# Attention output projection: per pair of heads with the output stationary, halo tokens apart in fp32

## Chip, cores and metric
One Trainium2 chip, 8 cores. Each core works on 256 of the 2,048 tokens. The metric is the device time in microseconds of the slowest core.

## Reference
One decoder layer, cut to what bears on the change (16 heads of 64, 2 key/value heads, model width 1,024):

```python
out = jnp.einsum('bkgnqs,bnskd->bnqkgd', probs, vb).reshape(B, S, H * HD)
mix = out @ w_o                                                # (tokens, 1024) x (1024, 1024)
x = layer_norm(ALPHA * x + mix, ln1_g, ln1_b)
ple = (p @ ple_w) * jax.nn.sigmoid(x @ ple_gate_w + ple_gate_b)
h = causal_depthwise_conv(x @ w_up, conv_w, conv_b)            # width 3: needs the two tokens before
g, u = jnp.split(h, 2, axis=-1)
ffn = (jax.nn.gelu(g, approximate=True) * u) @ w_down
x = layer_norm(ALPHA * x + ffn + ple, ln2_g, ln2_b)
```

## The kernel before
Every core computes its 256 tokens and, for the convolution, the two tokens before them (the halo), so most matmuls move 258 columns. Each fp32 operand is split into a high and a low fp32r part, ScalarE making the high and VectorE or GpSimd the low one, and a product is three matmuls (high x high, high x low, low x high). Weights come in units of 128 x 1,024 in a fixed order through six raw and six split buffers; a raw buffer is loaded again once its low part is made, a split buffer is filled again once TensorE has used it. Attention runs over eight pairs of heads in a software pipeline; the halo's attention is a chain of its own beside the last pair. The output projection keeps a block of w_o stationary and moves the 258 attention outputs, so its result has features on partitions; it is added to x and turned back to rows by transposes, whose results the first layer norm reads. After the norm come the gates, and then the feed-forward part, about two thirds of the span.

Of the kernel before, what the change touches and what calls it, by code (L numbers as in the profile page):

```python
# [19 lines left out]
P = 128  # L20
# [22 lines left out]
LATE = 4  # L43
FIRST = ("k", "q0", "v")
ORDER = ([("e", t) for t in range(KT // 2)] + [("q", j) for j in range(1, PAIRS)] + [("p", 0)]
         + [("o", n) for n in range(KT)] + [("p", 1)] + [("g", k) for k in range(KT)] + [("ug", 0), ("uu", 0)]
# [7 lines left out]
WARM_START, WARM_LN1 = 16, 5  # L54
# [17 lines left out]
T_END = T_REAL + 1  # L72
# [6 lines left out]
Z_PARTS = [(0, 4), (4, 6), (6, 7), (7, 8)]  # L79
ZN_PARTS = [(0, 1), (1, 4), (4, 7), (7, 8)]  # L80
# [3 lines left out]
def low_on_vector(u):  # L84

    kind, i = ORDER[u]
    return (kind == "d" and 1 <= i < NF - LATE) or (kind in ("o", "g") and i % 2 == 1) or (kind, i) == ("ug", 0)

# [5 lines left out]
def build(nc, xT, pT_in, w_first, w_q, w_o, w_ple, w_gate, w_up, w_down, columns, tables, halo_tables, sinks,  # L94
# [5 lines left out]
    with ExitStack() as ctx:  # L100
# [37 lines left out]
        oh, ol, zn, gate = share([("oh", [P, PAIRS, NQ], F32R), ("ol", [P, PAIRS, NQ], F32R)],  # L138
# [24 lines left out]
        ho = new("ho", [P, KV * HD])  # L163
        hsink, hm, hbias, hsmx, hesink, hden, hrden = (
# [10 lines left out]
        def sem(name):  # L175
# [25 lines left out]
        z_ok, z_turned, z_read, ln1_ok, zn_ve, zn_act = sem("z_ok"), sem("z_turned"), sem("z_read"), sem("ln1_ok"), sem("zn_ve"), \  # L201
            sem("zn_act")
# [16 lines left out]
        B_K, B_H, B_HS = B_PT[0], 0, (0, 6)  # L219
        B_O, B_X1, B_PLE, B_HALO = (0, 1), (1, 2), ((1, 1), (2, 3)), 3  # L220
# [5 lines left out]
        def z_rows(b, n, end=None):  # L226

            end = end or n + 1
            if n == KT - 1:
                return bank[B_O[0]][:, b * P:(b + 1) * P]  # L230
            return bank[rows_bank(b, n // 4)][:, n % 4 * P:(n % 4 + end - n) * P]

# [10 lines left out]
        def early_part(u, i):  # L243

            width = len(FIRST) * P if ORDER[u][0] == "e" else HALF
            return slice(i * width, (i + 1) * width)

# [18 lines left out]
        def _(sp):  # L266
            def load(u):
                kind, i = ORDER[u]
                if RAW <= u < RAW + EARLY:
                    sp.wait_ge(early_lo, 2 * (u - RAW + 1))  # L270
                elif u >= RAW:
                    sp.wait_ge(*low_done(u - RAW))
                sp.dma_start(raw[u % RAW][:, :], weights[kind](i)).then_inc(raw_in[u % RAW], 16)
# [32 lines left out]
            for row, to in ((ln1_g, g1_b), (ln1_b, b1_b), (gate_b, gate_bb)):  # L306
                sp.dma_start(to[:, :], row[0, :].partition_broadcast(P)).then_inc(rows1_in, 16)
            for u in range(UNIT["o", 0], UNIT["ug", 1]):
                load(u)
# [12 lines left out]
        def _(pe):  # L322
# [5 lines left out]
            def stationary(u, o, x, x_ready=None):  # L328
# [3 lines left out]
                for k in range(KT):  # L332
                    if x_ready == o_lo and k == PAIRS - 1:
                        pe.wait_ge(o_lo, PAIRS)
# [60 lines left out]
            def turn_prob(j):  # L395

                for b in range(TB):
                    pe.wait_ge(exps_ok, j * TB + b + 1)
                    if j >= 1:
                        pe.wait_ge(probT_ok[b], j)  # L400
# [6 lines left out]
            def weigh_v(j):  # L407
# [4 lines left out]
                if j == PAIRS - 2:  # L412
                    pe.wait_ge(h_read, 1)
# [18 lines left out]
            def halo_scores():  # L432
                pe.wait_ge(hq_ok, 1)
                pe.wait_ge(o_lo, PAIRS - 3)
# [31 lines left out]
            def embed(i, b, k):  # L466
# [5 lines left out]
                if k == 0 and (i, b) != (0, 0):  # L472
                    pe.wait_ge(ple_ok, 1 if i == 0 else 2)
# [6 lines left out]
            def keep_warm(n):  # L480

                for _ in range(n):
                    pe.matmul(bank[B_O[1]][:, 0:P], ones[:, :], ones[:, :], start=True, stop=True, skip_group_check=True)

            def project_o(n):

                if n == 0:
                    pe.wait_ge(h_lo, 1)
                    pe.wait_ge(o_lo, PAIRS - 1)
                if n == 1:  # L490
                    pe.wait_ge(ple_ok, TB)
                if n >= 2:
                    pe.wait_ge(z_ok, n - 1)
                stationary(UNIT["o", n], bank[B_O[n % 2]][:, 0:NQ], tokens(os_, 0, NQ), o_lo)

            def turn_z(n):

                pe.wait_ge(z_ok, n + 1)
                if n == Z_PARTS[1][1]:
                    pe.wait_ge(z_read, 2)  # L500
                for b in range(TB):
                    last = pe.transpose(z_rows(b, n), x_raw[:, n, NK - TOK + b * P:NK - TOK + (b + 1) * P], ident[:, :])  # L502
                last.then_inc(z_turned, 1)
# [119 lines left out]

            halo_scores()
            scores(PAIRS - 1)
# [4 lines left out]
            halo_turn_prob()  # L630
            embed(0, 1, 1)
            halo_weigh_v()
            weigh_v(PAIRS - 1)
            halo_turn_o()
            turn_rden(PAIRS - 1)


            for n in range(KT):
                project_o(n)
                if n >= 1:  # L640
                    turn_z(n - 1)
            embed(1, 0, 0)
            turn_z(KT - 1)
            embed(1, 0, 1)
            for k in range(2):
                embed(1, 1, k)
# [4 lines left out]
            for k in range(KT):  # L651
# [3 lines left out]
                if k == 0:  # L655
                    pe.wait_ge(ple_ok, 2 * TB)
# [15 lines left out]
        def _(sc):  # L672
# [52 lines left out]
            def o_high(j):  # L725
                sc.wait_ge(o_ok, j + 1)
                copy(oh[:, j, HALO:NQ], bank[B_PV[j % 2]][:, 0:TOK]).then_inc(o_hi, 1)
# [31 lines left out]
            for j in range(PAIRS):  # L759
# [9 lines left out]
                else:  # L769
                    halo_exps()  # L770
                    prob_out(PAIRS - 1)
# [5 lines left out]
                else:  # L777
                    high("o", j + 2 - PAIRS)
# [7 lines left out]
            sc.wait_ge(h_oT, 1)  # L786
            copy(oh[:, :, 0:HALO], bank[B_H][:, 0:HR].rearrange("p (t j) -> p j t", t=HALO)).then_inc(h_hi, 1)
# [3 lines left out]
            for n in range(2, KT):  # L791
                high("o", n)
            high("p", 1)
            for k in range(3):
                high("g", k)
            ple_out(1, 0)


            sc.wait_ge(ln1_ok, 1)
            def normalise_z(part):  # L800
                n, end = ZN_PARTS[part]
                if part == len(ZN_PARTS) - 1:
                    sc.wait_ge(zn_ve, part + 1)
                sc.activation(zn[:, 1, n * P:end * P], z_rows(1, n, end), ACT.Identity, scale=rstd[:, 1, :],
                              bias=shift[:, 1, :]).then_inc(zn_act, 1)

            normalise_z(0)
            normalise_z(1)
            ple_out(1, 1)
            for k in range(KT):  # L810
                sc.wait_ge(x1_sum, k + 1)
                copy(x1h[:, k, HALO:NQ], bank[B_X1[k % 2]][:, 0:TOK]).then_inc(x1_hi, 1)
                if k in (0, 1):
                    normalise_z(k + 2)
# [48 lines left out]
        def _(ve):  # L863
# [59 lines left out]
            def low_o(j):  # L923
                ve.wait_ge(o_hi, j + 1)
                ve.tensor_tensor(ol[:, j, HALO:NQ], bank[B_PV[j % 2]][:, 0:TOK], f32(oh[:, j, HALO:NQ]),
# [23 lines left out]
            for j in range(PAIRS):  # L949
                if j >= 2:  # L950
                    divide_o(j - 2)
                if j >= 1:
                    prob_out(j - 1)
                if j == PAIRS - 1:
# [6 lines left out]
                logits(j)  # L961
# [13 lines left out]
                if j == PAIRS - 1:  # L975
# [5 lines left out]
                    ve.wait_ge(h_turned, 1)  # L981
                    ve.tensor_copy(hprobT[:, :, :].rearrange("p h r -> p (h r)"), bank[B_H][:, 0:KV * HR])
                    ve.tensor_copy(hprobT_first[0:HALO, :, :].rearrange("p h r -> p (h r)"),
                                   bank[B_H][0:HALO, KV * HR:2 * KV * HR]).then_inc(h_probT, 1)
                    prob_out(PAIRS - 1)
                inverse(j)
            ve.wait_ge(h_exp, 1)
# [3 lines left out]
            own()  # L991
# [4 lines left out]
            divide_o(PAIRS - 2)  # L996
            low_o(PAIRS - 2)
            ve.wait_ge(h_hi, 1)
            ve.tensor_tensor(ol[:, :, 0:HALO], bank[B_H][:, 0:HR].rearrange("p (t j) -> p j t", t=HALO),
                             f32(oh[:, :, 0:HALO]), ALU.subtract).then_inc(h_lo, 1)  # L1000
            divide_o(PAIRS - 1)
            low_o(PAIRS - 1)
            low("o", 1)

            def ln_stats(b, part, src):
                return ve.bn_stats(stats[:, b, part, :], src)

            def ln1_stats(first, end):

                for b in range(TB):  # L1010
                    for n in range(first, end):
                        last = ln_stats(b, n, z_rows(b, n))
                return last
# [321 lines left out]
```

## Time and profile before

| | |
|---|---|
| time, median of 3 (lowest to highest) | 329.68 us (328.74 to 342.57) |
| time of the profiled execution | 329.38 us |
| its span on the slowest core (all cores) | 327.6 us (324.8 to 327.6) |
| granted TensorE clock of the slowest core | 0.987 |
| TensorE busy | 314.9 us, 96% |
| VectorE, ScalarE, GpSimd busy | 66%, 56%, 59% |
| DMA, share of 16 engines | 52.9%, 55.19 MB |
| low part of a unit of weights (GpSimd, mean) | 2,556 to 2,947 ns |

The times are those of the slowest core. The span is that of the profiled execution on its slowest core; the busy share of TensorE is an average over stages, and of a stage the timeline tells more.

### The profile page before, as it was taken

What the parts mean: (1) busy time and instruction counts of PE and PEld (TensorE: products, weight loads), DVE (VectorE), ACT (ScalarE), POOL (GpSimd) and SP (SyncE); (2) the same over time, 40 slices, a digit from 0 to 9 for tenths busy, and PEclk for the clock granted to TensorE, in tenths of its full rate; (3) what the DMA queues carried; (4) which work ended last, traced back from release to release, by engine and by line L of the source; (5) the groups of instructions that cost most, each with busy time, mean ns of one, the idle gap of its engine ahead of it and who ended that gap; (6) DMA issues with size and microseconds to landing.
All of it is one profiled execution on the core that took longest, in us unless ns stands there. A gap on an engine that the chain in (4) does not pass through costs nothing.

```text
span 327.6 us, 5932 instructions; the slowest of 8 cores (324.8 to 327.6 us)
## 1 busy us (share of the span) xinstructions
PE 314.9 (96%) x2245; PEld 288.3 (88%) x2245; DVE 214.9 (66%) x398; ACT 182.0 (56%) x344; POOL 191.9 (59%) x100
## 2 busy tenths in 40 slices
PE   8699999999999999999999999999999999999991
PEld 8698888867999788999999999999999999999981
DVE  2546666765996655457665597688679668644465
ACT  4447887788530733895555555555555555556400
POOL 1005535413963341999997777776666666698800
PEclk9789999999999999999999999999999999999998
DMA  7996931212839068656666555555555555582003
GB/s 176 288 328 188 270 120 64 72 58 68 255 131 283 37 123 327 190 173 180 207 181 196 199 182 173 192 174 175 189 178 184 195 192 195 192 249 74 0 2 128
DMA packets 17196, 55.57 MB, mean 170 GB/s; under 512 B 2304, under 2 KB 3472, under 8 KB 17168
## 3 DMA queue, kind: packets, MB, share of 16 engines
q1 hardware_dynamic: 17168, 55.19, 52.9%
q8 instruction: 18, 0.29, 0.4%
q14 instruction: 10, 0.08, 0.1%
HBM read 54.13 MB, written 1.05 MB: 168 GB/s over the span
## 4 chain that ended last, share of the span: by engine, by line
PE 87%; ACT 4%; DVE 3%; DMA 2%; issue 1%; POOL 1%; SPq 1%; DVEq 1%; ACTq 0%
PE bank L324 27%; PE bank L325 26%; PE bank L326 26%; DMA raw<-w_first 2%; PE bank L381 2%; PE bank L403 2%; PE bank L419 2%; ACT prob L695 1%; POOL w5l L1190 1%; PE bank L538 1%; PE bank L502 1%; PE bank L427 1%; PE bank L519 1%; DVE prob L898 1%; DVEq L866 0%
## 5 line engine op out<-in xcount | busy, mean ns | idle before, releaser
L838 ACT ACTIVATE tap<-bank,cols 128x256 f32<-128x256 f32 x44 | 25.0, 568 | 67.2 <-PE bank L326 67.2
L1190 POOL TENSOR_TENSOR w5l<-raw,w5h 128x1024 fp32r<-128x1024 f32 x13 | 38.3, 2947 | 27.0 <-ACT w5h L674 26.9
L1125 DVE SCALAR_TENSOR_TENSOR tap<-bank,cols,tap 128x256 f32<-128x256 f32 x44 | 21.2, 483 | 43.9 <-ACT tap L838 43.4
L1190 POOL TENSOR_TENSOR w1l<-raw,w1h 128x1024 fp32r<-128x1024 f32 x13 | 33.2, 2556 | 25.5 <-ACT w1h L674 25.5
L1190 POOL TENSOR_TENSOR w4l<-raw,w4h 128x1024 fp32r<-128x1024 f32 x13 | 33.2, 2556 | 17.4 <-ACT w4h L674 17.3
L1190 POOL TENSOR_TENSOR w2l<-raw,w2h 128x1024 fp32r<-128x1024 f32 x14 | 41.0, 2929 | 4.1 <-ACT w2h L674 4.1
L326 PE MATMUL bank<-x1h,w5l 128*128 128x258 f32 x88 | 25.0, 284 | 0.0
L872 DVE TENSOR_TENSOR w0l<-raw,w0h 128x1024 fp32r<-128x1024 f32 x10 | 24.9, 2489 | 0.0
L324 PE MATMUL bank<-x1h,w5h 128*128 128x258 f32 x88 | 24.9, 282 | 0.0
L325 PE MATMUL bank<-x1l,w5h 128*128 128x258 f32 x88 | 24.8, 282 | 0.0
L1127 DVE SCALAR_TENSOR_TENSOR bank<-bank,cols,tap 128x256 f32<-128x256 f32 x44 | 21.7, 493 | 3.3
L324 PE MATMUL bank<-x1h,w2h 128*128 128x258 f32 x80 | 22.7, 283 | 0.0
L326 PE MATMUL bank<-x1h,w4l 128*128 128x258 f32 x80 | 22.7, 283 | 0.0
L326 PE MATMUL bank<-x1h,w1l 128*128 128x258 f32 x80 | 22.6, 283 | 0.0
L325 PE MATMUL bank<-x1l,w4h 128*128 128x258 f32 x80 | 22.6, 283 | 0.0
L324 PE MATMUL bank<-x1h,w1h 128*128 128x258 f32 x80 | 22.6, 282 | 0.0
L325 PE MATMUL bank<-x1l,w2h 128*128 128x258 f32 x80 | 22.6, 282 | 0.0
L324 PE MATMUL bank<-x1h,w4h 128*128 128x258 f32 x80 | 22.5, 282 | 0.0
L325 PE MATMUL bank<-x1l,w1h 128*128 128x258 f32 x80 | 22.5, 282 | 0.0
L326 PE MATMUL bank<-x1h,w2l 128*128 128x258 f32 x80 | 22.4, 280 | 0.0
L872 DVE TENSOR_TENSOR w3l<-raw,w3h 128x1024 fp32r<-128x1024 f32 x9 | 22.0, 2450 | 0.0
L695 ACT ACTIVATE prob<-prob,negm 128x256 f32<-128x256 f32 x32 | 15.9, 499 | 9.8 <-DVE negm L898 9.8
(337 smaller groups left out, 1093.7 us busy)
## 6 DMA issues: line engine op xcount, KB each, us to landing
raw<-w_up SPq DMA_DIRECT2D x44, 512.0 KB, 5.0
raw<-w_down SPq DMA_DIRECT2D x22, 512.0 KB, 4.4
raw<-w_o SPq DMA_DIRECT2D x8, 512.0 KB, 3.3
raw<-w_gate SPq DMA_DIRECT2D x8, 512.0 KB, 5.3
raw<-w_q SPq DMA_DIRECT2D x6, 512.0 KB, 9.9
raw<-w_first SPq DMA_DIRECT2D x3, 384.0 KB, 8.8
raw<-w_ple SPq DMA_DIRECT2D x2, 512.0 KB, 5.0
g_b<-ln_g SPq DMA_DIRECT2D x2, 512.0 KB, 7.5
```

The lines of the kernel that those rows point to most:

```text
L324: pe.matmul(o, a[0], b[0], start=start, stop=False, skip_group_check=True)
L325: pe.matmul(o, a[0], b[1], start=False, stop=False, skip_group_check=True)
L326: return pe.matmul(o, a[1], b[0], start=False, stop=stop, skip_group_check=True)
L381: last = pe.matmul(bank[B_QK[h]][:, b * 2 * P:(b + 1) * 2 * P], qs[a][h * HD:(h + 1) * HD, j, HALO + b * P:HALO + (b + 1) * P], ks[e][h * ...
L403: last = pe.transpose(bank[B_PT[b]][:, (2 * kt + h) * P:(2 * kt + h + 1) * P], prob[:, b, h, kt * P:(kt + 1) * P], ident[:, :])
L419: last = pe.matmul(bank[B_PV[j % 2]][h * HD:(h + 1) * HD, first:end], v[:, t, h * HD:(h + 1) * HD], probT[:, slots, h, :], start=t == 1, s ...
L695: last = sc.activation(prob[:, b, h, :], prob[:, b, h, :], ACT.Exp, scale=-1.0, bias=negm[:, j % 2, b, h:h + 1], accum_out=den[:, j % 2, b ...
L838: sc.activation(tap[a][:, :], up_bank(kind, f)[:, HALO:NQ], ACT.Identity, scale=cols[:, c + 2:c + 3], bias=cols[:, c + 3:c + 4]).then_inc( ...
L872: ve.tensor_tensor(w[1][:, :], raw[u % RAW][:, :], f32(w[0][:, :]), ALU.subtract).then_inc(w_lo_ve, 1)
L1125: ve.scalar_tensor_tensor(tap[a][:, :], src[:, 1:1 + TOK], cols[:, c + 1:c + 2], tap[a][:, :], ALU.mult, ALU.add)
L1127: return ve.scalar_tensor_tensor(src[:, 0:TOK], src[:, 0:TOK], cols[:, c:c + 1], tap[a][:, :], ALU.mult, ALU.add)
L1190: gp.tensor_tensor(w[1][:, :], raw[u % RAW][:, :], f32(w[0][:, :]), ALU.subtract).then_inc(w_lo_gp, 1)
```

## The change
The output projection now goes by pairs of heads: a block of 128 tokens of one pair's attention output is stationary, 512 columns of w_o move, and the result has tokens on partitions, in four PSUM banks that accumulate over the eight pairs. The first four pairs are projected into the first half of the columns, then into the second; the last four follow block by block. The layer norm reads these banks, with x loaded once more as rows (1 MB). The two halo tokens leave the fp32r projection: plain fp32 matmuls move the raw weights, 512 columns at a time, past 32 stationary columns, into four groups of 32 partitions of one bank, which eight small matmuls later add up and turn. Raw w_o buffers are loaded again only after these have read them. The halo's attention steps move in between the first pairs. The diff, cut to its core:

```diff
+O_FIRST = 4
 FIRST = ("k", "q0", "v")
 ORDER = ([("e", t) for t in range(KT // 2)] + [("q", j) for j in range(1, PAIRS)] + [("p", 0)]
-         + [("o", n) for n in range(KT)] + [("p", 1)] + [("g", k) for k in range(KT)] + [("ug", 0), ("uu", 0)]
+         + [("o", j) for j in range(PAIRS)] + [("p", 1)] + [("g", k) for k in range(KT)] + [("ug", 0), ("uu", 0)]
...
-WARM_START, WARM_LN1 = 16, 5
+WARM_START, WARM_LN1 = 16, 2
...
-        oh, ol, zn, gate = share([("oh", [P, PAIRS, NQ], F32R), ("ol", [P, PAIRS, NQ], F32R)],
+        oh, ol, zn, gate = share([("oh", [P, PAIRS, TOK], F32R), ("ol", [P, PAIRS, TOK], F32R)],
...
-        B_K, B_H, B_HS = B_PT[0], 0, (0, 6)
-        B_O, B_X1, B_PLE, B_HALO = (0, 1), (1, 2), ((1, 1), (2, 3)), 3
+        B_K, B_H, B_HS = B_PT[0], 0, (0, B_PT[1])
+        B_WARM, B_X1, B_PLE, B_HALO = 1, (1, 2), ((1, 1), (2, 0)), 3
...
+                elif u >= RAW and ORDER[u - RAW][0] == "o":
+                    sp.wait_ge(halo_used, 1 + ORDER[u - RAW][1] // O_FIRST)
...
+            for b in range(TB):
+                sp.dma_start(x_tok[:, b, :], x_rows[b]).then_inc(x_tok_in, 16)
...
-            def project_o(n):
-
-                if n == 0:
-                    pe.wait_ge(h_lo, 1)
-                    pe.wait_ge(o_lo, PAIRS - 1)
-                if n == 1:
-                    pe.wait_ge(ple_ok, TB)
-                if n >= 2:
-                    pe.wait_ge(z_ok, n - 1)
-                stationary(UNIT["o", n], bank[B_O[n % 2]][:, 0:NQ], tokens(os_, 0, NQ), o_lo)
-
-            def turn_z(n):
-
-                pe.wait_ge(z_ok, n + 1)
-                if n == Z_PARTS[1][1]:
-                    pe.wait_ge(z_read, 2)
-                for b in range(TB):
-                    last = pe.transpose(z_rows(b, n), x_raw[:, n, NK - TOK + b * P:NK - TOK + (b + 1) * P], ident[:, :])
-                last.then_inc(z_turned, 1)
+
+            def project_o(j, b, half, last_use):
+
+                u = UNIT["o", j]
+                pe.wait_ge(*low_done(u))
+                pe.wait_ge(o_lo, PAIRS if half or j >= O_FIRST else j + 1)
+                w = split[u % SPLIT]
+                last = mm3(bank[rows_bank(b, half)][:, :], [os_[i][:, j, b * P:(b + 1) * P] for i in range(2)],
+                           [w[i][:, half * HALF:(half + 1) * HALF] for i in range(2)], j == 0, j == PAIRS - 1)
+                if last_use:
+                    last.then_inc(w_used, 1)
+                return last
+
+            def project_halo(first, end):
+
+                pe.wait_ge(h_lo, 1)
+                for j in range(first, end):
+                    w = raw_of(UNIT["o", j])
+                    for half in range(2):
+                        g = (j % 2 * 2 + half) * 32
+                        last = pe.matmul(bank[B_HALO][g:g + 32, :], hoT[:, j, :], w[:, half * HALF:(half + 1) * HALF],
+                                         start=j < 2, stop=j >= PAIRS - 2, skip_group_check=True)
+                last.then_inc(halo_used, 1)
+
+            def turn_halo():
+
+                pe.wait_ge(hsum_ok, 1)
+                for k in range(KT):
+                    sel = T_SEL + k // 4 * HALO
+                    last = pe.matmul(halo_sums()[:, k, :], hsum[:, k % 4 * P:(k % 4 + 1) * P], table[:, sel:sel + HALO],
+                                     start=True, stop=True, skip_group_check=True)
+                last.then_inc(hz_turned, 1)
...
+            scores(PAIRS - 1)
             halo_scores()
-            scores(PAIRS - 1)
             embed(0, 1, 0)
             weigh_v(PAIRS - 2)
             turn_rden(PAIRS - 2)
             turn_prob(PAIRS - 1)
-            halo_turn_prob()
             embed(0, 1, 1)
-            halo_weigh_v()
             weigh_v(PAIRS - 1)
-            halo_turn_o()
-            turn_rden(PAIRS - 1)
-
-
-            for n in range(KT):
-                project_o(n)
-                if n >= 1:
-                    turn_z(n - 1)
+
+            for j in range(O_FIRST):
+                for b in range(TB):
+                    project_o(j, b, 0, False)
+                if j == 0:
+                    halo_turn_prob()
+                    turn_rden(PAIRS - 1)
+                elif j == 1:
+                    halo_weigh_v()
+                elif j == 2:
+                    halo_turn_o()
+            project_halo(0, O_FIRST)
+            for j in range(O_FIRST):
+                for b in range(TB):
+                    project_o(j, b, 1, b == TB - 1)
+            for b in range(TB):
+                for half in range(2):
+                    if (b, half) == (TB - 1, 1):
+                        project_halo(O_FIRST, PAIRS)
+                    for j in range(O_FIRST, PAIRS):
+                        last = project_o(j, b, half, (b, half) == (TB - 1, 1))
+                    if (b, half) != (TB - 1, 1):
+                        last.then_inc(o_ps, 1)
             embed(1, 0, 0)
-            turn_z(KT - 1)
             embed(1, 0, 1)
+            turn_halo()
             for k in range(2):
                 embed(1, 1, k)
             keep_warm(WARM_LN1)
...
+            for n in range(2, 3):
+                high("o", n)
             rden_out(PAIRS - 1)
             o_high(PAIRS - 1)
             ple_out(0, 1)
-            for n in range(2, KT):
+            high("o", 3)
+            sc.wait_ge(h_oT, 1)
+            copy(hoT[:, :, 0:HALO], bank[B_H][:, 0:HR].rearrange("p (t j) -> p j t", t=HALO)).then_inc(h_lo, 1)
+            for n in range(4, PAIRS):
                 high("o", n)
             high("p", 1)
-            for k in range(3):
-                high("g", k)
-            ple_out(1, 0)
-
-
+            high("g", 0)
+
+
+            sc.wait_ge(*used("o", PAIRS - 1))
             sc.wait_ge(ln1_ok, 1)
             def normalise_z(part):
                 n, end = ZN_PARTS[part]
-                if part == len(ZN_PARTS) - 1:
-                    sc.wait_ge(zn_ve, part + 1)
-                sc.activation(zn[:, 1, n * P:end * P], z_rows(1, n, end), ACT.Identity, scale=rstd[:, 1, :],
-                              bias=shift[:, 1, :]).then_inc(zn_act, 1)
-
-            normalise_z(0)
-            normalise_z(1)
+                sc.activation(zn[:, 0, n * P:end * P], z_rows(0, n, end), ACT.Identity, scale=rstd[:, 0, :],
+                              bias=shift[:, 0, :]).then_inc(zn_act, 1)
+
+            for part in range(2):
+                normalise_z(part)
+            sc.wait_ge(halo_used, 2)
+            copy(hsum[:, :], bank[B_HALO][:, :]).then_inc(hsum_ok, 1)
+            high("g", 1)
+            ple_out(1, 0)
+            normalise_z(2)
             ple_out(1, 1)
+            high("g", 2)
...
+                    low("o", 1)
                     prob_out(PAIRS - 1)
                 inverse(j)
+            divide_o(PAIRS - 2)
+            low_o(PAIRS - 2)
             ve.wait_ge(h_exp, 1)
             ve.tensor_tensor(hden[0:HR, :], hden[0:HR, :], hesink[0:HR, :], ALU.add)
             own()
             ve.reciprocal(hrden[0:HR, :], hden[0:HR, :])
-            own()
+            ve.wait_ge(h_turned, 1)
+            ve.tensor_copy(hprobT[:, :, :].rearrange("p h r -> p (h r)"), bank[B_H][:, 0:KV * HR])
+            ve.tensor_copy(hprobT_first[0:HALO, :, :].rearrange("p h r -> p (h r)"),
+                           bank[B_H][0:HALO, KV * HR:2 * KV * HR]).then_inc(h_probT, 1)
+            divide_o(PAIRS - 1)
+            low_o(PAIRS - 1)
+            low("o", 3)
             ve.wait_ge(h_pv, 1)
             ve.tensor_tensor(ho[0:HR, :].rearrange("r (h d) -> r h d", h=KV),
                              bank[B_H][0:HR, TOK:TOK + KV * HD].rearrange("r (h d) -> r h d", h=KV),
                              hrden[0:HR, :].unsqueeze(2).to_broadcast([HR, KV, HD]), ALU.mult).then_inc(h_o, 1)
-            divide_o(PAIRS - 2)
-            low_o(PAIRS - 2)
-            ve.wait_ge(h_hi, 1)
-            ve.tensor_tensor(ol[:, :, 0:HALO], bank[B_H][:, 0:HR].rearrange("p (t j) -> p j t", t=HALO),
-                             f32(oh[:, :, 0:HALO]), ALU.subtract).then_inc(h_lo, 1)
-            divide_o(PAIRS - 1)
-            low_o(PAIRS - 1)
-            low("o", 1)
 
...
-            for n in range(KT):
-                if n in (KT - 2, KT - 1):
-                    first, end = Z_PARTS[n - KT + 2]
-                    ve.wait_ge(z_turned, end)
-                    ln1_stats(first, end).then_inc(z_read, 1)
-                ve.wait_ge(*used("o", n))
-                ve.scalar_tensor_tensor(x_raw[:, n, NK - NQ:NK], x_raw[:, n, NK - NQ:NK], ALPHA, bank[B_O[n % 2]][:, 0:NQ],
-                                        ALU.mult, ALU.add).then_inc(z_ok, 1)
-                if n % 2 == 0 and n + 3 < KT:
-                    low("o", n + 3)
-                if n == 1:
-
-                    ve.wait_ge(rows1_in, 16 * 3)
-                    ve.tensor_scalar(g1_b[:, :], g1_b[:, :], ALPHA, None, ALU.mult)
-                    ve.tensor_scalar(b1_b[:, :], b1_b[:, :], ALPHA, None, ALU.mult).then_inc(rows1_ok, 1)
-                if n == 5:
-                    low("g", 1)
-            for n, end in Z_PARTS[2:]:
-                ve.wait_ge(z_turned, end)
-                ln1_stats(n, end)
-            own()
+            low("o", 5)
+            ve.wait_ge(rows1_in, 16 * 3)
+            ve.tensor_scalar(g1_b[:, :], g1_b[:, :], ALPHA, None, ALU.mult)
+            ve.tensor_scalar(b1_b[:, :], b1_b[:, :], ALPHA, None, ALU.mult).then_inc(rows1_ok, 1)
+            low("o", 7)
+            ve.wait_ge(x_tok_in, 16 * TB)
             for b in range(TB):
-                ln_var(b, KT)
-            own()
-            ve.tensor_scalar(rstd[:, :, 0], mv[:, :, 1], EPS, None, ALU.add).then_inc(ln1_var, 1)
-            ve.wait_ge(ln1_rstd, 1)
-            ln_shift(1).then_inc(ln1_ok, 1)
+                for half in range(2):
+                    if (b, half) == (TB - 1, 1):
+                        ve.wait_ge(*used("o", PAIRS - 1))
+                    else:
+                        ve.wait_ge(o_ps, 2 * b + half + 1)
+                    z = bank[rows_bank(b, half)][:, :]
+                    ve.scalar_tensor_tensor(z, x_tok[:, b, half * HALF:(half + 1) * HALF], ALPHA, z, ALU.mult, ALU.add)
+                    own()
+                    ln_stats(b, half, z)
+                own()
+                ln_var(b, 2)
+                own()
+                ve.tensor_scalar(rstd[:, b, :], mv[:, b, 1:2], EPS, None, ALU.add).then_inc(ln1_var, 1)
+                if b == 0:
+                    ve.wait_ge(ln1_rstd, 1)
+                    ln_shift(0).then_inc(ln1_ok, 1)
+            ve.wait_ge(ln1_rstd, 2)
 
             def normalise_z(part):
                 n, end = ZN_PARTS[part]
-                ve.tensor_scalar(zn[:, 0, n * P:end * P], z_rows(0, n, end), mv[:, 0, 0:1], rstd[:, 0, :],
+                ve.tensor_scalar(zn[:, 1, n * P:end * P], z_rows(1, n, end), mv[:, 1, 0:1], rstd[:, 1, :],
                                  ALU.subtract, ALU.mult).then_inc(zn_ve, 1)
 
             normalise_z(0)
             normalise_z(1)
+
+            def halo_z():
+                halo = x_raw[:, :, NK - NQ:NK - TOK]
+                ve.wait_ge(hz_turned, 1)
+                ve.scalar_tensor_tensor(halo, halo, ALPHA, halo_sums(), ALU.mult, ALU.add).then_inc(hz_ok, 1)
...
-            gp.wait_ge(h_max, 1)
             lows(UNIT["o", 0], UNIT["o", 1])
             spread_rden(PAIRS - 1)
-            lows(UNIT["o", 1], UNIT["g", 3])
-            gp.wait_ge(ln1_var, 1)
-            gp.tensor_tensor(rstd[:, :, 0], rstd[:, :, 0], mhalf[:, 0:TB], ALU.pow).then_inc(ln1_rstd, 1)
+            lows(UNIT["o", 1], UNIT["g", 1])
+            for b in range(TB):
+                gp.wait_ge(ln1_var, b + 1)
+                gp.tensor_tensor(rstd[:, b, :], rstd[:, b, :], mhalf[:, 0:1], ALU.pow).then_inc(ln1_rstd, 1)
+            lows(UNIT["g", 1], UNIT["g", 3])
...
-        "w_o": a["attn_w_o"][0].reshape(KV, PAIRS, HD, KT, P).transpose(3, 0, 2, 1, 4).reshape(KT, P, D),
+        "w_o": a["attn_w_o"][0].reshape(KV, PAIRS, HD, D).transpose(1, 0, 2, 3).reshape(PAIRS, P, D),
```

## Rows read from the trace of the kernel before
**Rows 1.** Timeline of the slowest core, output projection: start us, us, engine, line, operation.
```profile
78.39 0.39 PE L324 MATMUL bank<-oh,w0h 128*128 128x258 f32 x1 [0.27 <-DVE ol L999]
...
103.03 0.29 PE L326 MATMUL bank<-oh,w1l 128*128 128x258 f32 x1
...
109.06 0.47 PE L538 MATMUL bank<-w3h,x1h 128*128 128x512 f32 x1 [0.55 <-issue]
```
**Rows 2.** The same view, two matmuls of 512 columns in a row.
```profile
105.46 0.39 PE L326 MATMUL bank<-w2h,pl 128*128 128x512 f32 x1
...
105.69 0.40 PE L324 MATMUL bank<-w2h,ph 128*128 128x512 f32 x1
```
**Rows 3.** The same view, plain fp32 matmuls of the last pair and what follows them.
```profile
76.28 0.28 PE L458 MATMUL bank<-v_first,hprobT_first 2*16 2x64 f32 x2
...
76.50 1.09 PE L419 MATMUL bank<-probT,v 128*64 128x256 f32 x12
...
77.52 0.23 PE L464 MATMUL bank<-ident,ho 16*128 16x16 f32 x1
```

More of the change, by code:

```diff
@@ L71 @@
 T_REAL = T_QS + PAIRS
-T_END = T_REAL + 1
+T_SEL = T_REAL + 1
+T_END = T_SEL + 2 * HALO
 H_DIST = 0
@@ L78 @@
 H_END = H_SINK + KV
-Z_PARTS = [(0, 4), (4, 6), (6, 7), (7, 8)]
-ZN_PARTS = [(0, 1), (1, 4), (4, 7), (7, 8)]
+ZN_PARTS = [(0, 1), (1, 4), (4, 8)]
 ZN_FIRST = [n for n, _ in ZN_PARTS]
@@ L86, in low_on_vector, with build @@
     kind, i = ORDER[u]
-    return (kind == "d" and 1 <= i < NF - LATE) or (kind in ("o", "g") and i % 2 == 1) or (kind, i) == ("ug", 0)
+    return (kind == "d" and 1 <= i < NF - LATE) or (kind in ("o", "g") and i % 2 == 1 and (kind, i) != ("g", 1)) or (kind, i) == ("ug", 0)
 def lows_before(u, vector):
     return sum(low_on_vector(i) == vector for i in range(EARLY, u))
-def build(nc, xT, pT_in, w_first, w_q, w_o, w_ple, w_gate, w_up, w_down, columns, tables, halo_tables, sinks,
+def build(nc, xT, pT_in, w_first, w_q, w_o, w_ple, w_gate, w_up, w_down, x_rows, columns, tables, halo_tables, sinks,
           ln1_g, ln1_b, gate_b, ln2_g, ln2_b, out):
@@ L163, in build @@
         ho = new("ho", [P, KV * HD])
+        hoT = new("hoT", [P, PAIRS, 32])
+        hsum = new("hsum", [P, HALF])
+        x_tok = new("x_tok", [P, TB, D])
         hsink, hm, hbias, hsmx, hesink, hden, hrden = (
@@ L200, in build @@
         ple_ps, ple_ok = sem("ple_ps"), sem("ple_ok")
-        z_ok, z_turned, z_read, ln1_ok, zn_ve, zn_act = sem("z_ok"), sem("z_turned"), sem("z_read"), sem("ln1_ok"), sem("zn_ve"), \
-            sem("zn_act")
+        o_ps, ln1_ok, zn_ve, zn_act, x_tok_in = sem("o_ps"), sem("ln1_ok"), sem("zn_ve"), sem("zn_act"), sem("x_tok_in")
+        halo_used = sem("halo_used")
+        hsum_ok, hz_turned, hz_ok = sem("hsum_ok"), sem("hz_turned"), sem("hz_ok")
         x1_turned, x1_sum, x1_hi, x1_lo = sem("x1_turned"), sem("x1_sum"), sem("x1_hi"), sem("x1_lo")
@@ L228, in z_rows, with halo_sums @@
             end = end or n + 1
-            if n == KT - 1:
-                return bank[B_O[0]][:, b * P:(b + 1) * P]
             return bank[rows_bank(b, n // 4)][:, n % 4 * P:(n % 4 + end - n) * P]
+        def halo_sums():
+            return bank[B_HALO][:, HALF // 2:HALF // 2 + KT * HALO].rearrange("p (k t) -> p k t", k=KT)
         def q_bank(j):
@@ L246, in early_part, with raw_of @@
             return slice(i * width, (i + 1) * width)
+        def raw_of(u):
+            return raw[u % RAW]
         def used(kind, i):
@@ L326, in mm3, with stationary @@
                 return pe.matmul(o, a[1], b[0], start=False, stop=stop, skip_group_check=True)
-            def stationary(u, o, x, x_ready=None):
+            def stationary(u, o, x):
                 pe.wait_ge(*low_done(u))
@@ L332, in stationary @@
                 for k in range(KT):
-                    if x_ready == o_lo and k == PAIRS - 1:
-                        pe.wait_ge(o_lo, PAIRS)
                     last = mm3(o, [blocks(w[i])[:, k, :] for i in range(2)], [x[i](k) for i in range(2)],
@@ L398, in turn_prob @@
                     pe.wait_ge(exps_ok, j * TB + b + 1)
+                    if (j, b) == (PAIRS - 1, 1):
+                        pe.wait_ge(h_read, 1)
                     if j >= 1:
@@ L411, in weigh_v @@
                     pe.wait_ge(o_lo, j - 1)
-                if j == PAIRS - 2:
-                    pe.wait_ge(h_read, 1)
                 for b in range(TB):
@@ L433, in halo_scores @@
                 pe.wait_ge(hq_ok, 1)
-                pe.wait_ge(o_lo, PAIRS - 3)
+                pe.wait_ge(q_lo, PAIRS)
+                pe.wait_ge(probT_ok[1], PAIRS - 1)
                 for n, (a, e) in enumerate(((0, 0), (0, 1), (1, 0))):
@@ L471, in embed @@
                     pe.wait_ge(p_lo, 1)
-                if k == 0 and (i, b) != (0, 0):
-                    pe.wait_ge(ple_ok, 1 if i == 0 else 2)
+                if (i, b, k) == (0, 1, 0):
+                    pe.wait_ge(ple_ok, 1)
                 w = split[u % SPLIT]
@@ L482, in keep_warm @@
                 for _ in range(n):
-                    pe.matmul(bank[B_O[1]][:, 0:P], ones[:, :], ones[:, :], start=True, stop=True, skip_group_check=True)
-            def project_o(n):
-                if n == 0:
-                    pe.wait_ge(h_lo, 1)
-                    pe.wait_ge(o_lo, PAIRS - 1)
-                if n == 1:
-                    pe.wait_ge(ple_ok, TB)
-                if n >= 2:
-                    pe.wait_ge(z_ok, n - 1)
-                stationary(UNIT["o", n], bank[B_O[n % 2]][:, 0:NQ], tokens(os_, 0, NQ), o_lo)
@@ L496, in turn_z @@
-            def turn_z(n):
-                pe.wait_ge(z_ok, n + 1)
-                if n == Z_PARTS[1][1]:
-                    pe.wait_ge(z_read, 2)
-                for b in range(TB):
-                    last = pe.transpose(z_rows(b, n), x_raw[:, n, NK - TOK + b * P:NK - TOK + (b + 1) * P], ident[:, :])
-                last.then_inc(z_turned, 1)
+                    pe.matmul(bank[B_WARM][:, 0:P], ones[:, :], ones[:, :], start=True, stop=True, skip_group_check=True)
+            def project_o(j, b, half, last_use):
[8 more added lines that the diff above has]
+                return last
@@ L655, in _ @@
                 if k == 0:
-                    pe.wait_ge(ple_ok, 2 * TB)
+                    pe.wait_ge(hz_ok, 1)
                     halo_mean(x_raw[:, :, NK - NQ:NK - TOK])
@@ L726, in o_high @@
                 sc.wait_ge(o_ok, j + 1)
-                copy(oh[:, j, HALO:NQ], bank[B_PV[j % 2]][:, 0:TOK]).then_inc(o_hi, 1)
+                copy(oh[:, j, :], bank[B_PV[j % 2]][:, 0:TOK]).then_inc(o_hi, 1)
             def ple_out(i, b):
@@ L769, in _ @@
                 else:
+                    prob_out(PAIRS - 1)
                     halo_exps()
-                    prob_out(PAIRS - 1)
                 exp_sink(j)
@@ L776, in _ @@
                     high("p", 0)
-                else:
-                    high("o", j + 2 - PAIRS)
+                elif j == PAIRS - 2:
+                    high("o", 0)
+                if j == PAIRS - 2:
+                    high("o", 1)
                 if j == 1:
@@ L785, in _ @@
             o_high(PAIRS - 2)
-            sc.wait_ge(h_oT, 1)
-            copy(oh[:, :, 0:HALO], bank[B_H][:, 0:HR].rearrange("p (t j) -> p j t", t=HALO)).then_inc(h_hi, 1)
+            for n in range(2, 3):
+                high("o", n)
             rden_out(PAIRS - 1)
@@ L812, in _ @@
                 copy(x1h[:, k, HALO:NQ], bank[B_X1[k % 2]][:, 0:TOK]).then_inc(x1_hi, 1)
-                if k in (0, 1):
-                    normalise_z(k + 2)
                 if k + 3 < KT:
@@ L924, in low_o @@
                 ve.wait_ge(o_hi, j + 1)
-                ve.tensor_tensor(ol[:, j, HALO:NQ], bank[B_PV[j % 2]][:, 0:TOK], f32(oh[:, j, HALO:NQ]),
+                ve.tensor_tensor(ol[:, j, :], bank[B_PV[j % 2]][:, 0:TOK], f32(oh[:, j, :]),
                                  ALU.subtract).then_inc(o_lo, 1)
@@ L953, in _ @@
                     prob_out(j - 1)
+                logits(j)
                 if j == PAIRS - 1:
@@ L960, in _ @@
                     last.then_inc(h_read, 1)
-                logits(j)
                 if j + 1 < PAIRS:
@@ L980, in _ @@
                     ve.tensor_tensor(hsmx[0:HR, :], hal[0:HR, H_SINK:H_SINK + KV], hbias[0:HR, :], ALU.add).then_inc(h_max, 1)
[L981 to L984, printed above, removed]
+                    low("o", 1)
                     prob_out(PAIRS - 1)
                 inverse(j)
+            divide_o(PAIRS - 2)
+            low_o(PAIRS - 2)
             ve.wait_ge(h_exp, 1)
@@ L995, in _ @@
                              hrden[0:HR, :].unsqueeze(2).to_broadcast([HR, KV, HD]), ALU.mult).then_inc(h_o, 1)
-            divide_o(PAIRS - 2)
-            low_o(PAIRS - 2)
-            ve.wait_ge(h_hi, 1)
-            ve.tensor_tensor(ol[:, :, 0:HALO], bank[B_H][:, 0:HR].rearrange("p (t j) -> p j t", t=HALO),
-                             f32(oh[:, :, 0:HALO]), ALU.subtract).then_inc(h_lo, 1)
-            divide_o(PAIRS - 1)
-            low_o(PAIRS - 1)
-            low("o", 1)
             def ln_stats(b, part, src):
                 return ve.bn_stats(stats[:, b, part, :], src)
[L1008 to L1013, printed above, removed]
             def ln_var(b, parts):
@@ L1084, in _ @@
             normalise_z(2)
-            normalise_z(3)
             low_x1(1)
+            halo_z()
             for k in range(KT):
@@ L1177, in _ @@
             gp.memset(mhalf[:, :], -0.5)
+            gp.memset(hoT[:, :, :], 0.0)
             for i in range(2):
@@ L1240, in _ @@
             for b in range(TB):
-                gp.wait_ge(zn_act if b else zn_ve, len(ZN_PARTS))
+                gp.wait_ge(zn_ve if b else zn_act, len(ZN_PARTS))
                 gp.tensor_tensor(y[:, b, :], zn[:, b, :], g1_b[:, :], ALU.mult)
@@ L1280, in shape_tables @@
     halo = np.zeros((HR, H_END - KV), np.float32)
+    for group in range(4):
+        for t in range(HALO):
+            table[32 * group + t, T_SEL + group % 2 * HALO + t] = 1.0
     for t in range(HALO):
@@ L1324 @@
             "xT": feature_blocks(halo_and_tokens(x, core, NK - TOK)), "pT": feature_blocks(halo_and_tokens(p, core, 0)),
-            "tables": table, "halo_tables": np.ascontiguousarray(np.concatenate([halo, sinks], axis=1)), **shared})
+            "x_rows": np.ascontiguousarray(x[core * TOK:(core + 1) * TOK].reshape(TB, P, D)), "tables": table, "halo_tables": np.ascontiguousarray(np.concatenate([halo, sinks], axis=1)), **shared})
     nc = bacc.Bacc("TRN2", target_bir_lowering=False, num_devices=1)
-    names = ["xT", "pT", "w_first", "w_q", "w_o", "w_ple", "w_gate", "w_up", "w_down", "columns", "tables", "halo_tables", "sinks",
+    names = ["xT", "pT", "w_first", "w_q", "w_o", "w_ple", "w_gate", "w_up", "w_down", "x_rows", "columns", "tables", "halo_tables", "sinks",
              "ln1_g", "ln1_b", "gate_b", "ln2_g", "ln2_b"]
```

## Prediction
> TensorE bounds the kernel here: between the first matmul of the output projection and the first of the gates it hardly rests, so what counts is how long its instructions take in order.
>
> Removed. The projection runs from 78.39 to 103.15 us, 24.8 us with its transposes [rows 1]. The new one has 8 x 2 x 2 x 3 = 96 matmuls of 512 columns, which start 0.23 us apart [rows 2]: 22.1 us, so 2.7 us less. It also no longer waits for the halo's attention; the last pair's weighing starts at 76.50 and ends at 77.52 [rows 3], so about 1.3 us is won there.
>
> Added. The halo's small matmuls, hidden in part before, now stand between the first pairs: about 1.5 us at 0.22 us each [rows 3]. The halo's projection is 16 fp32 matmuls of 512 columns, 8,192 in all. The six fp32 matmuls of the weighing, 1,024 columns on two column groups, take 1.02 us [rows 3]; at that rate it is 8.2 us, and 4.1 us if four groups run side by side. I take 5. Turning the halo, eight matmuls at 0.22 us, falls into the layer norm's gap between 103.3 and 109.06 us [rows 1], with 2.8 us of embedding already there; I count 0.5 us. The last two w_o units wait for buffers that the halo's first half holds, then need a load and two conversions: about 1 us. The layer norm itself changes little, and the feed-forward part not at all.
>
> Sum: -2.7 - 1.3 + 1.5 + 5 + 0.5 + 1 = +4.0 us, on 329.7; I shade it to 333.
>
> The strongest way to the other side: the four groups of the halo overlap fully and fill stretches in which TensorE would have waited anyway, so that only some 2 us are left of it and the loads come in time; then it ends near 328.5 us.
>
> I predict 333 us, 8 in 10 between 327.5 and 338.5; faster by over 2% 0.04, within 2% 0.76, slower by over 2% 0.2.

## The result and the profile after

The change makes the kernel slower: the ratio of the time after to the time before is 1.0305, with a 95% interval of 1.0259 to 1.0352. The profiled execution took 338.81 us where that of before took 329.38 us. Executions in which one die's clock was lower than the other's are left out of all ratios here; they are why the median of all four, 343.52 us, lies higher.

| | before | after |
|---|---|---|
| profiled execution | 329.38 us | 338.81 us |
| span of the slowest core (all cores) | 327.6 us (324.8 to 327.6) | 337.0 us (329.9 to 337.0) |
| granted TensorE clock of the slowest core | 0.987 | 0.977 |
| TensorE busy | 314.9 us, 96% | 321.0 us, 95% |
| DMA | 55.19 MB | 56.24 MB |

The slowest core is now core 6. Its timeline of TensorE (start us, us, engine, line, operation) has the first and the last matmul of the output projection and the first one of the gates, which answer to [rows 1]; two matmuls of 512 columns in a row, which answer to [rows 2]; and the halo's fp32 matmuls with what follows them, which answer to [rows 3]:

```profile
75.67 0.50 PE L338 MATMUL bank<-w0h,oh 128*128 128x512 f32 x1
76.00 0.39 PE L339 MATMUL bank<-w0l,oh 128*128 128x512 f32 x1
76.23 0.40 PE L340 MATMUL bank<-w0h,ol 128*128 128x512 f32 x1
...
83.97 1.93 PE L517 MATMUL bank<-raw,hoT 128*32 128x512 f32 x16
85.82 0.50 PE L338 MATMUL bank<-w0h,oh 128*128 128x512 f32 x1
...
94.65 0.50 PE L338 MATMUL bank<-w0h,oh 128*128 128x512 f32 x1 [1.69 <-POOL w0l L1227]
...
96.15 0.54 PE L338 MATMUL bank<-w1h,oh 128*128 128x512 f32 x1 [0.53 <-DVE w1l L916]
96.49 0.62 PE L339 MATMUL bank<-w1l,oh 128*128 128x512 f32 x1
96.91 0.63 PE L340 MATMUL bank<-w1h,ol 128*128 128x512 f32 x1
...
108.63 0.40 PE L340 MATMUL bank<-w1h,ol 128*128 128x512 f32 x1
...
116.79 0.76 PE L563 MATMUL bank<-w3h,x1h 128*128 128x512 f32 x1 [0.68 <-issue]
```

From the first matmul of the projection to the last it is 33.0 us where it was 24.6 us, and from there to the gates 8.2 us where it was 6.0 us. In the middle TensorE waits twice, for the low parts of the last two units of w_o, and then starts matmuls of 512 columns 0.43 us apart instead of 0.23 us. The chain of waits of the same core (start us, us, what) shows where those two units were:

```profile
84.04 1.90 PE bank L517 x16
85.95 0.33 SPq L285
86.32 7.43 DMA raw<-w_o
93.78 1.06 ACT w1h L712
94.87 1.24 DVE w1l L916
96.15 0.54 PE bank L338
...
110.08 0.50 ACT hsum L712
110.62 1.95 PE bank L526 x16
...
116.79 3.73 PE bank L563 x8
```

The load is issued when the halo's matmuls have read the raw buffer (84.04 to 85.94 us), lands 7.4 us later, and is then converted twice. The windows of the core (busy time of each engine in the stretch, then PEclk, the granted clock of TensorE, DMA share and GB/s) show the clock that follows a rest:

```profile
86.00:96.00 10.00, 7.93 (x33) 5.86 (x33) 3.48 (x4) 3.12 (x3) 2.44 (x2) 1.00 0.70 210
96.00:100.00 4.00, 3.85 (x10) 3.02 (x11) 1.49 (x3) 1.12 (x2) 3.86 (x2) 0.57 0.00 0
100.00:106.00 6.00, 6.00 (x36) 3.53 (x34) 3.25 (x7) 0.00 (x0) 1.42 (x2) 1.00 0.01 3
...
114.00:122.00 8.00, 7.32 (x27) 5.80 (x27) 2.94 (x7) 4.09 (x6) 5.77 (x3) 0.60 0.69 265
```

The waits differ from core to core, the halo's work does not. So the timelines of all eight cores, before and after, were cut into three stretches: A, from the first score matmul of the second pair of heads to the first matmul of the output projection; B, from there to its last matmul; C, from there to the first matmul of the gates. From the gates to the first matmul of the feed-forward part it is 24.25 us before and 24.4 to 24.5 us after on seven cores, 25.9 us on core 6, whose granted clock is 0.60 from 114 to 122 us. The cores also do not begin alike: the second pair starts at 30.97 us on the slowest core of before (core 5) and at 28.47 us on core 6 after. So core 6 is 10.2 us longer in A to C and 1.6 us longer behind them, less the 2.5 us that it began earlier: 9.3 us, where the slowest spans differ by 9.4 us.

| us | A | B | C | sum |
|---|---|---|---|---|
| before, all cores | 47.3 to 47.5 | 24.6 to 24.8 | 6.0 | 78.1 |
| after, core 3 | 47.3 | 29.3 | 7.4 | 84.0 |
| after, core 6 | 47.2 | 33.0 | 8.2 | 88.3 |
| after, all cores | 45.8 to 47.3 | 29.2 to 33.0 | 7.4 to 8.8 | 82.7 to 88.3 |

### The profile page after: what moved, and what is told of

The parts are those of the page before. It is cut to its first block, busy times and chain, and to the rows that moved or that the text cites. A ratio compares the mean times of both kernels' runs of the same rounds, so it can differ in the third digit from the quotient of the medians.

```text
span 337.0 us, 5808 instructions; the slowest of 8 cores (329.9 to 337.0 us)
## 1 busy us (share of the span) xinstructions
PE 321.0 (95%) x2175; PEld 284.2 (84%) x2175; DVE 205.2 (61%) x381; ACT 182.0 (54%) x344; POOL 191.8 (57%) x103
## 3 DMA queue, kind: packets, MB, share of 16 engines
q1 hardware_dynamic: 17456, 56.24, 51.2%
HBM read 55.19 MB, written 1.05 MB: 167 GB/s over the span
## 4 chain that ended last, share of the span: by engine, by line
PE 85%; DMA 4%; ACT 4%; DVE 3%; issue 1%; SPq 1%; POOL 1%; DVEq 0%; ACTq 0%
PE bank L338 25%; PE bank L340 24%; PE bank L339 24%; PE bank L431 2%; DMA raw<-w_o 2%; DMA raw<-w_first 2%; PE bank L417 2%; PE bank L393 2%; PE bank L517 1%; PE bank L563 1%; PE bank L439 1%; ACT w1h L712 1%; POOL w5l L1227 1%; PE bank L544 1%; ACT prob L733 1%
## 5 line engine op out<-in xcount | busy, mean ns | idle before, releaser
L1227 POOL TENSOR_TENSOR w4l<-raw,w4h 128x1024 fp32r<-128x1024 f32 x14 | 34.6, 2472 | 21.8 <-ACT w4h L712 21.7
L339 PE MATMUL bank<-x1l,w5h 128*128 128x258 f32 x88 | 24.8, 282 | 0.0
L916 DVE TENSOR_TENSOR w0l<-raw,w0h 128x1024 fp32r<-128x1024 f32 x10 | 23.7, 2372 | 0.0
L916 DVE TENSOR_TENSOR w3l<-raw,w3h 128x1024 fp32r<-128x1024 f32 x9 | 21.1, 2341 | 1.0 <-ACT w3h L712 1.0
L712 ACT ACTIVATE w0h<-raw 128x1024 fp32r<-128x1024 f32 (+1 forms) x17 | 16.8, 989 | 8.0 <-DMA raw<-w_o 6.5
```

What stands on the lines that cost most here:

```text
L339: pe.matmul(o, a[0], b[1], start=False, stop=False, skip_group_check=True)
L712: return sc.activation(o, i, ACT.Copy)
L916: ve.tensor_tensor(w[1][:, :], raw[u % RAW][:, :], f32(w[0][:, :]), ALU.subtract).then_inc(w_lo_ve, 1)
L1227: gp.tensor_tensor(w[1][:, :], raw[u % RAW][:, :], f32(w[0][:, :]), ALU.subtract).then_inc(w_lo_gp, 1)
```

## Experiments

Theory A: the halo's own work on TensorE makes the loss. Theory B: the raw buffers held for it do, through late loads, rests of TensorE and a lower clock.

**Raw buffers not held.** The halo's matmuls move other data, so the halo's values are other ones.

```diff
-                elif u >= RAW and ORDER[u - RAW][0] == "o":
-                    sp.wait_ge(halo_used, 1 + ORDER[u - RAW][1] // O_FIRST)
...
+                pe.wait_ge(x_tok_in, 16 * TB)
...
-                    w = raw_of(UNIT["o", j])
+                    w = x_tok[:, j % TB, :]
```

> The changed kernel, but the halo's 16 fp32 matmuls move x_tok instead of the raw w_o, so that a raw buffer is loaded again once its low part is made, as before; the matmuls keep number and size, the halo's values are other ones. Theory A (the halo's own work on TensorE: two bursts of 1.9 us, 1.9 us of turning and the longer gap of the layer norm, some 6 us on every core, against 338.8 us for the change and 328.7 before): the waits of 0.2 to 2.1 us for the last two w_o units and part of the slow-clock stretches go, so 334 to 336 us. Theory B (held raw buffers: late loads, TensorE rests, its clock falls): most of the 10 us goes, 329 to 332 us.

Measured: ratio 1.0173 (1.0145 to 1.0202), profiled execution 333.57 us. B is 28.6 us on every core, and the waits for the last two units are gone: on the slowest core the last load of w_o is issued at about 74 us, where core 6 of the changed kernel issued it at 86.3 us. C is 7.4 us on seven cores, 8.8 us on one. So 1.3 of the 3.05% go and 1.7% stay: the time is at what theory A expected, and theory B's part is not small.

**Narrow halo matmuls, buffers held.**

```diff
-                        last = pe.matmul(bank[B_HALO][g:g + 32, :], hoT[:, j, :], w[:, half * HALF:(half + 1) * HALF],
+                        last = pe.matmul(bank[B_HALO][g:g + 32, 0:32], hoT[:, j, :], w[:, half * HALF:half * HALF + 32],
...
-                for k in range(KT):
-                    sel = T_SEL + k // 4 * HALO
-                    last = pe.matmul(halo_sums()[:, k, :], hsum[:, k % 4 * P:(k % 4 + 1) * P], table[:, sel:sel + HALO],
-                                     start=True, stop=True, skip_group_check=True)
+                last = pe.matmul(bank[B_HALO][:, HALF // 2:HALF // 2 + KT * HALO], hsum[:, 0:P], ident[:, 0:KT * HALO],
+                                 start=True, stop=True, skip_group_check=True)
```

> The changed kernel, with raw buffers held as in it, but the halo's 16 fp32 matmuls move 32 of their 512 columns and the eight matmuls that turn the halo are one; the rest of the halo's projection is left out. Theory A: 3.5 us of matmuls and 1.6 us of turning go on every core, so 332 to 334 us. Theory B: the loads are still late (1.8 us less so), 336 to 338 us.

Measured: ratio 1.0169 (1.0152 to 1.0186), 333.4 to 334.3 us, which is the time that theory A expected. By core the two theories part. On two cores the loads come nearly in time and A, B and C sum to 77.6 us, under the 78.1 us of before. On the slowest core they sum to 84.3 us, and there the waits of TensorE (who waited for whom: us in total, times, longest) begin with a unit whose load was held back:

```profile
PE bank L338 <- POOL w0l L1225: 3.6, 1, 3.6
PE bank L450 <- DVE probT L958: 1.3, 1, 1.3
PE bank L561 <- POOL w4l L1225: 1.1, 1, 1.1
```

So each theory holds for a part.

**Both together.** The two edits above in one kernel.

> Both of the two others: halo matmuls of 32 columns that move x_tok, one turning matmul, no held raw buffers. What is left of the change is the attention output as the stationary operand with 512 columns moving. Both theories expect it at or under the kernel before, 326 to 330 us, since its 96 matmuls take about 22.5 us where 24.6 us went; if it is over 331 us, a third cause is at work (the order of the halo's scores, the x rows, or the layer norm on the rows).

Measured: 331.02 and 331.39 us, two times without an interval, where the kernel before took 328.05 to 330.01 us beside it. That is just over the 331 us from which a third cause was to be looked for. B is 27.6 to 29.2 us although the halo is narrow and no load is late. The timelines of VectorE and GpSimd on core 5 have the cause:

```profile
85.98 0.68 DVE L1055 TENSOR_SCALAR g_b<-g_b 128x1024 f32<-128x1024 f32 x1
86.59 2.90 DVE L1056 TENSOR_SCALAR b_b<-b_b 128x1024 f32<-128x1024 f32 x1
89.41 3.40 DVE L913 TENSOR_TENSOR w1l<-raw,w1h 128x1024 fp32r<-128x1024 f32 x1
...
86.00 2.94 POOL L1224 TENSOR_TENSOR w0l<-raw,w0h 128x1024 fp32r<-128x1024 f32 x1 [1.02 <-ACT w0h L709]
88.89 2.84 POOL L1224 TENSOR_TENSOR w2l<-raw,w2h 128x1024 fp32r<-128x1024 f32 x1
91.69 3.36 POOL L1224 TENSOR_TENSOR w3l<-raw,w3h 128x1024 fp32r<-128x1024 f32 x1
```

VectorE scales the two rows of the first norm before it makes the low part of the last w_o unit. With early loads GpSimd makes its own low parts just then (on this core from 86.00 to 95.05 us almost without a break). The first row, begun 0.02 us before GpSimd's first conversion, takes 0.68 us. The second takes 2.90 us and ends 0.55 us after that conversion has ended (88.94 us), w1l takes 3.40 us and ends 1.08 us after the next has ended (91.73 us). TensorE waits 1.92 us for w1l; the matmuls that follow start 0.43 us apart. With the buffers held, VectorE had scaled the rows long before that unit came (on core 6 of the changed kernel from 87.07 to 88.35 us).

**The halo's scores put back.** They go ahead of the last pair's scores and into the bank of before, with their waits (in short).

```diff
-        B_K, B_H, B_HS = B_PT[0], 0, (0, B_PT[1])
+        B_K, B_H, B_HS = B_PT[0], 0, (0, 6)
...
-                pe.wait_ge(q_lo, PAIRS)
-                pe.wait_ge(probT_ok[1], PAIRS - 1)
+                pe.wait_ge(o_lo, PAIRS - 3)
...
-            scores(PAIRS - 1)
             halo_scores()
+            scores(PAIRS - 1)
```

> The changed kernel with the halo's scores back in the place and the bank of before, ahead of the scores of the last pair. In the changed kernel TensorE rests 1.3 us before them, and on four of eight cores the clock is then low for some us, 1.4 us longer to the output projection. Theory A and theory B both leave the rest of the loss in place: 337 to 339 us; if TensorE's rest at this place starts the slow-clock stretches that follow, 334 to 336 us.

Measured: ratio 1.0295 (1.0268 to 1.0322). A becomes 46.0 us on every core, so up to 1.3 us is won there on the five cores (not four, as was expected) where it had been 47.2 us or more, but B is still 29.1 to 32.4 us, and the time stays within the interval of the change. This rest of TensorE is not what starts the later losses.

**The form alone.** Narrow halo, buffers not held, the halo's scores put back, and the low part of the last w_o unit made before the rows.

```diff
+            low("o", 7)
             ve.wait_ge(rows1_in, 16 * 3)
             ve.tensor_scalar(g1_b[:, :], g1_b[:, :], ALPHA, None, ALU.mult)
             ve.tensor_scalar(b1_b[:, :], b1_b[:, :], ALPHA, None, ALU.mult).then_inc(rows1_ok, 1)
-            low("o", 7)
```

> Narrow halo matmuls (32 of 512 columns, of x_tok; one turning matmul; the rest of the halo's projection is left out), raw buffers not held, and two more undone: the halo's scores back ahead of the last pair's, and VectorE makes the low part of the last w_o unit before it scales the two rows of the first norm, since with the rows first TensorE waited 1.9 us for that part. What is left is the new form of the projection. If the losses named so far (halo work, held buffers, the two waits) are all there is, it ends at or under the kernel before, 326 to 329 us with 328.4 before; over 330.5 us the form itself, the x rows or the norm on rows cost more than they save.

Measured: ratio 0.9972 (0.9953 to 0.9991). A is 46.0, B 25.4 and C 5.85 us on every core, 77.3 us against 78.1 us before. The rows of x and the norm on rows are still in this kernel, so they cost nothing that shows. What the order of VectorE's work is worth was not run by itself; putting the scores back had left B as it was, so the fall of B from up to 29.2 us is put down to the order.

**The same with the full halo.** Only the two halo edits differ from the kernel above: 512 columns, eight turning matmuls.

> The same without the waits, but with the halo's full matmuls of 512 columns (of x_tok) and its eight turning matmuls. The difference to the other kernel of this pair is the halo's own work with nothing else in the way: theory A, by the traces 3.2 us of matmuls and 1.6 us of turning, expects 4 to 5 us more, 331 to 333.5 us; theory B, that this work costs only through the buffers it holds, expects under 1.5 us more.

Measured: ratio 1.0133 (1.0078 to 1.0187). B is 28.6 us on every core, 3.2 us more; C is 7.4 us on two cores and 8.2 to 8.8 us on six, 1.5 to 3.0 us more. The timeline of TensorE after the halo's turning, on the slowest core, shows what happens on the six:

```profile
106.90 1.95 PE L524 MATMUL bank<-table,hsum 128*128 128x2 f32 x16 [0.20 <-ACT hsum L710]
108.71 0.48 PE L336 MATMUL bank<-w2h,ph 128*128 128x512 f32 x1
109.03 0.54 PE L337 MATMUL bank<-w2l,ph 128*128 128x512 f32 x1
...
110.22 0.63 PE L337 MATMUL bank<-w2l,ph 128*128 128x512 f32 x1
110.64 0.63 PE L338 MATMUL bank<-w2h,pl 128*128 128x512 f32 x1
...
113.66 0.47 PE L561 MATMUL bank<-w3h,x1h 128*128 128x512 f32 x1 [0.83 <-issue]
```

and the windows of the same core show the granted clock:

```profile
106.00:109.00 3.00, 2.80 (x21) 2.31 (x20) 2.10 (x6) 2.95 (x5) 1.60 (x2) 1.00 0.00 0
109.00:113.60 4.60, 3.83 (x14) 3.05 (x12) 1.01 (x3) 1.97 (x4) 1.96 (x2) 0.63 0.34 114
113.60:118.00 4.40, 4.34 (x20) 3.35 (x21) 2.19 (x5) 2.37 (x4) 3.91 (x2) 1.00 0.34 111
```

Behind 1.8 us of matmuls of two columns, matmuls of 512 columns start 0.43 us apart and the mean clock of the stretch is 0.63, though TensorE hardly stood still: it was busy for 2.80 of the 3.00 us before. It does not always come: in the kernel with nothing undone but the held buffers, seven of eight cores kept C at 7.4 us behind the same matmuls. The two kernels of this pair differ by 1.0133 / 0.9972, that is 1.6% or 5.3 us, with no unit of w_o late in either: a little more than theory A's 4 to 5 us. The rest up to the change, 1.0305 / 1.0133 or 1.7%, is what was undone in both: held buffers above all (1.0173 with them alone undone). The halo's scores hardly count beside held buffers (1.0295 without them); with the buffers free the step from 1.0173 to 1.0133 is within the intervals, and what can be seen is a stretch A of 46.0 us on every core where it was 47.2 us on four.

## Why the prediction was wrong

The prediction was 333 us, 1% slower, within 327.5 to 338.5 us; the kernel came out 3.05% slower (1.0259 to 1.0352), with its profiled execution at 338.81 us. The direction was right, and the size was a third of the measured one.

**The main cause.** Two causes of about equal size make the loss. The first is the halo's own fp32 work on TensorE: 16 matmuls of 512 columns and eight turning matmuls, for two tokens that had ridden along as two of 258 columns. In a kernel without late weights, where they move rows of x in place of the raw weights, they cost 1.6%, some 5.3 us (ratio to before 1.0133 with them, 0.9972 with narrow ones and a single turning matmul). The second is that the raw weight buffers wait for this work: the last two units of w_o are loaded late, TensorE rests for them and on the slowest core then runs at the lower of its two clock levels. With the buffers not held, and the halo's matmuls the same in number and size but moving rows of x, the ratio fell from 1.0305 to 1.0173. The new form of the projection itself, with the halo's projection all but left out, is worth only 0.3% (0.9972).

The steps of the sum, one by one, with what they measured. Core 3 of the changed kernel has almost no waits for weights, core 6 is the slowest.

- **The column stream, forecast at 2.7 us less: mis-sized.** 96 matmuls at 0.23 us would be 22.1 us. On core 3 they took 24.1 us, 0.25 us each, against the 24.8 us of before: 0.7 us less. The pitch of 0.23 us was read inside a run of like matmuls; the ones next to other work start 0.3 us and more apart (nine intervals of about 0.33 us on core 3), and the halo's steps had cut the stream into many short runs.
- **The earlier start, forecast at 1.3 us less: it failed on five of eight cores.** From the second pair's first scores to the projection it was 47.3 to 47.5 us before, and 45.8 us on three cores after, but 47.2 to 47.3 us on the other five. (The rows behind the forecast show 0.87 us, from 77.52 to 78.39 us; the rest of the 1.3 us has no row.) The diff gave the halo's scores another bank, and with it a wait of 1.3 us, on every core, for VectorE's copy of the pair before; on those five cores the granted clock from 66 to 76 us was 0.83, on the other three 1.00. The new bank stood in the cut diff, the wait in the whole one; the prediction counted neither. With it undone the stretch was 46.0 us on every core, but the time hardly moved (1.0295).
- **The halo's small matmuls, forecast at 1.5 us more: right.** They take 1.5 us on core 3.
- **The halo's projection, forecast at 5 us more: too much.** Eight matmuls of 512 columns take 1.85 us (on core 6 from 83.97 to 85.82 us), so 16 take 3.7 us. The attention's fp32 matmuls run 1,024 columns on two column groups in 1.02 us, 1.0 ns a column; four groups run 4,096 in 1.85 us, 0.45 ns a column. So the four groups do run side by side. The Trainium skill says so in "TensorEngine Tiling (Array Packing)", Key Properties: different tiles can execute their matmuls in parallel. The trace agrees.
- **Turning the halo, forecast at 0.5 us more: mis-sized.** It takes 1.8 us in the gap of the layer norm, and the forecast had it nearly hidden there. But the gap had been filled with matmuls already, and the gates waited for what stood in TensorE's order. The gap grew from 6.0 to 7.4 us on three cores and to between 8.2 and 8.8 us on five, where the clock fell behind the turning; on core 6 the gates behind it took another 1.6 us more at a granted clock of 0.60.
- **The late loads, forecast at 1 us more: mis-sized, and the step that failed most.** The wait was seen, its size was not; no row stood behind the 1 us, and the clock behind a rest was not in it. The forecast had a load and two conversions; on core 6 the load alone took 7.4 us, TensorE rested for 1.69 and 0.53 us, and eight of the intervals between matmuls that followed were 0.43 us instead of 0.23 us, 1.6 us more. From the first matmul of the projection to the last it is 33.0 us on core 6 and 29.3 us on core 3, so the late weights cost core 6 3.7 us.

With these sizes the sum comes out. Core 3: -0.7 - 0.1 + 1.5 + 3.7 + 1.4 = 5.8 us, where its three stretches grew from 78.1 to 84.0 us. Core 6: 3.7 us more than core 3 for the late weights and 0.8 us more for the gap, 10.3 us in all, where they grew to 88.3 us. The metric takes the slowest core, so the waits of the worst one count, less what it began earlier: core 6 started its second pair 2.5 us before the slowest core of the old kernel did, and its span is 9.4 us longer, with the 1.6 us of its gates.

The strongest way to the other side was that the halo's groups overlap and fill stretches in which TensorE would have waited anyway. The first half came true and the second did not: TensorE had next to no such stretches (before, its waits from 64 to 115 us sum to 1.7 us), and the work in order made new ones.

What stays open: why the loads took longer on core 6. ScalarE began to convert the last unit 7.8 us after the first of the loads was issued (from 85.95 to 93.78 us), on core 3 5.2 us after it (from 85.79 to 90.95 us). Both issue four loads within about 1.3 us, so that is not the difference. From 90 to 92 us the DMA engines of both were busy throughout, but core 6's moved 207 GB/s and core 3's 410 GB/s; what slowed core 6's transfers the runs do not show. Nor do they show why a rest is followed by a low clock on one core and not on another.

## What to carry to other kernels

When a side product is taken out of a wide matmul, price it in TensorE time of its own, and ask next what it keeps busy: here, input buffers whose release had depended on one conversion came to depend on the end of a long chain, and the prefetch stopped for it. Read in the timeline how far ahead of use the loads run, and count that rests of TensorE can cost nearly as much again, in matmuls at the lower clock behind them (here 1.6 us behind 2.2 us of rests). A stage with a different wait on every core is forecast for its worst core, since that one sets the time.

## What the runs showed of the hardware

In the changed kernel, on the slowest core, rests of TensorE of 1.7 and 0.5 us were followed by eight intervals of 0.43 us between matmuls of 512 columns that otherwise start 0.23 us apart (granted clock 0.57 from 96 to 100 us, a mix of the level of 2.4 GHz and that of 1.2 GHz). On core 2 of the same execution a rest of 1.8 us was followed by intervals of 0.23 us, at a granted clock of 1.00. With the full halo work and no late weights, the low clock came behind 1.8 us of two-column matmuls with 0.2 us of rest (0.63 from 109.0 to 113.6 us), on six of eight cores. So a TensorE that the profile shows as busy did not always keep its clock here.

VectorE's scaling of a row of 1,024 took 0.68 us with GpSimd idle (twice from 87.07 to 88.35 us on core 6 of the changed kernel). With a narrow halo and the buffers not held it took 2.90 us beside GpSimd's conversions. VectorE's own conversion took 1.2 us alone (w1l on core 6, at 94.87 us) and 3.40 us beside them; both long ones ended 0.55 and 1.08 us after the conversion of GpSimd that had begun before them. The Trainium skill's "SBUF — State Buffer", Who interferes with whom, describes an exclusive lock on a port pair that the two engines share, under which the loser fully blocks; the trace agrees in kind, with these numbers. So the earlier loads, which took away one wait, brought another in that kernel, of 1.92 us for w1l: the two engines then convert at the same time.
